# Two decoder layers with sparse experts on one core: gate and up matrices of the last quart sent for before the sixth quart's down matrices

### Which function is being tuned?

```python
def hier_moe(h, w_group, b_group, w_expert, b_expert, w_gate, w_up, w_down):
    ...
    def expert_step(acc, params):
        wg, wu, wd, ge = params
        hh = jax.nn.silu(t @ wg) * (t @ wu)
        return acc + ge[:, None].astype(t.dtype) * (hh @ wd), None

    out, _ = lax.scan(expert_step, jnp.zeros_like(t), (w_gate, w_up, w_down, gates.T))
    return out.reshape(B, S, D)

for layer in range(DEPTH):
    h = rms_norm(x, attn_norm[layer])
    x = x + (even_mixer if layer % 2 == 0 else mla_mixer)(h, ...)
    x = x + hier_moe(rms_norm(x, ffn_norm[layer]), ...)
return rms_norm(x, final_norm)
```

### What does the change do?

Gate and up of quart 7 are issued as soon as gate and up of quart 5 have been used, ahead of down 5, and all three of the last down loads come behind: the order of the loads is gate and up 6, gate and up 7, down 5, down 6, down 7. Down 6 goes into another place (0, that gate and up 6 leave) and so waits for them and not for the products with down 5. On TensorE, ScalarE and VectorE, gate and up of quart 7 come before down of quart 5. The transposed hidden values of quart 7 are kept in xs, since place 0 is now in use. Three loads for layer 1 (kv_up, and gate and up of quart 0) wait for less than before, as their places are free earlier.

```diff
@@ -82,7 +82,7 @@
         w_dn = weights[:, :, :].rearrange("p s (e c n) -> p s e c n", e=LANES, c=FC)
         GU_AT = [[0, 1], [3, 4]]
         DN_AT = 2
-        LAST_KEPT_AT, LAST_DN_AT = 0, 1
+        SEVENTH_DN_AT, LAST_DN_AT = 0, 1
 
         LOW, HIGH, ROOM = range(3)
         DN_HALVES = [(LOW, HIGH), (ROOM, LOW), (HIGH, ROOM)] + 4 * [(LOW, HIGH)]
@@ -122,7 +122,8 @@
         hid = scr[:, 1024:1280].rearrange("p (c f) -> p c f", c=FC)
 
         hidT_kept = room[:, 0:2 * P * KEPT].rearrange("p (r n) -> p r n", r=KEPT)
-        last_kept = weights[:, LAST_KEPT_AT, 0:MAX_ROUNDS * 2 * P].rearrange("p (r n) -> p r n", r=MAX_ROUNDS)
+        last_kept = xs[:, :, :].rearrange("p t (k n) -> p (t k) n", n=2 * P)
+        assert last_kept.shape[1] == MAX_ROUNDS
         hidT = scr[:, 1280:1536].rearrange("p (c s) -> p c s", c=FC)
         comb = scr[:, 1536:1792]
         pick = scr[:, 1792:2048].rearrange("p (t e s) -> p t e s", t=T, e=LANES)
@@ -207,7 +208,7 @@
         gua_loaded = [sem("gate_up_01_loaded_even"), sem("gate_up_01_loaded_odd")]
         gub_loaded = [sem("gate_up_23_loaded_even"), sem("gate_up_23_loaded_odd")]
         dn_loaded = [sem("down_loaded_even"), sem("down_loaded_odd")]
-        dn_last = sem("last_down_right_half")
+        dn_last = [sem("last_down_left_half"), sem("last_down_right_half")]
         gain_loaded, wr_loaded, wr_ready = sem("gain_loaded"), sem("wr_loaded"), sem("wr_ready")
         early_loaded = sem("early_loaded")
         consts, kzero, ident_made = sem("consts"), sem("kzero"), sem("ident_made")
@@ -359,9 +360,11 @@
 
         def downs_landed(l, q):
 
-            of = [[sum(64 if at == ROOM else 32 for at in DN_HALVES[i]) if i < QUARTS - 1 else 64
-                   for i in range(n, QUARTS, 2)] for n in range(2)]
+            of = [[sum(64 if at == ROOM else 32 for at in DN_HALVES[i]) for i in range(n, QUARTS - 1, 2)] for n in range(2)]
             return l * sum(of[q % 2]) + sum(of[q % 2][:q // 2 + 1])
+
+        def dn_place(q):
+            return SEVENTH_DN_AT if q == QUARTS - 2 else DN_AT
 
         block = ctx.enter_context(nc.Block())
 
@@ -403,7 +406,7 @@
                                  down_dram[l, first].rearrange("p c n -> p (c n)")).then_inc(landed, 16)
                     return
                 for e in range(2):
-                    sp.dma_start(w_dn[:, DN_AT, 2 * at + e].rearrange("p c n -> p (c n)"),
+                    sp.dma_start(w_dn[:, dn_place(q), 2 * at + e].rearrange("p c n -> p (c n)"),
                                  down_dram[l, first + e].rearrange("p c n -> p (c n)")).then_inc(landed, 16)
 
             def load_down(l, q):
@@ -412,7 +415,7 @@
 
             def load_last_down(l, q):
 
-                for n, landed in enumerate((dn_loaded[1], dn_last)):
+                for n, landed in enumerate(dn_last):
                     for e in range(LANES):
                         sp.dma_start(w_dn[:, LAST_DN_AT, e, :, 512 * n:512 * n + 512],
                                      down_dram[l, q * LANES + e, :, :, 512 * n:512 * n + 512]).then_inc(landed, 16)
@@ -499,7 +502,7 @@
                 sp.wait_ge(b_done[l], through[1])
                 load_down_half(l, 2, 1)
 
-                for q in range(4, QUARTS):
+                for q in range(4, QUARTS - 2):
                     two_back, one_back = jobs_before(l, q - 2), jobs_before(l, q - 1)
                     sp.wait_ge(a_done[l], one_back)
                     load_gu(l, q, 0, q % 2)
@@ -508,7 +511,17 @@
                     load_down_half(l, q - 1, 0)
                     sp.wait_ge(b_done[l], one_back)
                     load_down_half(l, q - 1, 1)
-                sp.wait_ge(a_done[l], jobs_before(l, QUARTS - 1))
+                through = [jobs_before(l, q + 1) for q in range(QUARTS - 4, QUARTS - 1)]
+                sp.wait_ge(a_done[l], through[0])
+                load_gu(l, QUARTS - 2, 0, 0)
+                load_gu(l, QUARTS - 2, 1, 0)
+                sp.wait_ge(a_done[l], through[1])
+                load_gu(l, QUARTS - 1, 0, 1)
+                load_gu(l, QUARTS - 1, 1, 1)
+                sp.wait_ge(b_done[l], through[0])
+                load_down(l, QUARTS - 3)
+                sp.wait_ge(a_done[l], through[2])
+                load_down(l, QUARTS - 2)
                 load_last_down(l, QUARTS - 1)
 
             experts(0)
@@ -518,9 +531,11 @@
                         od_w_in[0].rearrange("(p c) n -> p c n", c=C))
             load_stream(1, stream_raw[1][:, 0:2 * QH * NH1].rearrange("p (c n) -> p c n", c=2),
                         od_w_q_up[0].rearrange("(c p) n -> p c n", p=P))
+            sp.wait_ge(b_done[0], jobs_before(0, QUARTS - 2))
+            sp.dma_start(kv_up_raw, od_w_kv_up[0]).then_inc(kv_up_loaded, 16)
+            sp.wait_ge(b_done[0], jobs_before(0, QUARTS - 1))
+            load_gu(1, 0, 0, 0)
             sp.wait_ge(b_done[0], jobs_before(0, QUARTS))
-            sp.dma_start(kv_up_raw, od_w_kv_up[0]).then_inc(kv_up_loaded, 16)
-            load_gu(1, 0, 0, 0)
             load_gu(1, 0, 1, 0)
             sp.wait_ge(z1_ready, 2)
             load_w_out(1, od_w_out, 1, 0)
@@ -968,7 +983,7 @@
                 m.then_inc(cT[l], 1)
 
             def dn_halves(q):
-                at = dn_at(DN_AT)
+                at = dn_at(dn_place(q))
                 return [m for half in DN_HALVES[q] for m in (at[0:2], at[2:4], dn_room)[half]]
 
             def down_combine(l, q, job):
@@ -988,13 +1003,13 @@
             def down_combine_last(l, job):
 
                 pe.wait_ge(hidT_sb[l], job + 1)
-                pe.wait_ge(dn_loaded[LAST % 2], downs_landed(l, LAST))
+                pe.wait_ge(dn_last[0], 16 * 4 * (l + 1))
                 down(l, dn_at(LAST_DN_AT), 0)
                 transpose_pick(l, job)
                 pe.wait_ge(comb_sb[l], job + 1)
                 pe.wait_ge(y_a[l], job + 1)
                 combine(l, 0)
-                pe.wait_ge(dn_last, 16 * 4 * (l + 1))
+                pe.wait_ge(dn_last[1], 16 * 4 * (l + 1))
                 down(l, dn_at(LAST_DN_AT), 1)
                 pe.wait_ge(y_d[l], job + 1)
                 combine(l, 1)
@@ -1007,11 +1022,11 @@
                 first6, end6 = jobs_of(pe, l, LAST - 1)
                 with pe.Fori(first6, end6) as job:
                     gather_gate_up(l, LAST - 1, 0, gen, job)
-                with pe.Fori(first5, end5) as job:
-                    down_combine(l, LAST - 2, job)
                 first7, end7 = jobs_of(pe, l, LAST)
                 with pe.Fori(first7, end7) as job:
                     gather_gate_up(l, LAST, 1, gen, job)
+                with pe.Fori(first5, end5) as job:
+                    down_combine(l, LAST - 2, job)
                 with pe.Fori(first6, end6) as job:
                     down_combine(l, LAST - 1, job)
                 with pe.Fori(first7, end7) as job:
@@ -1236,11 +1251,11 @@
                 first6, end6 = jobs_of(act, l, QUARTS - 2)
                 with act.Fori(first6, end6) as job:
                     gathered_and_hidden(l, job, slot_of(job))
-                with act.Fori(first5, end5) as job:
-                    down_out(l, job, slot_of(job))
                 first7, end7 = jobs_of(act, l, QUARTS - 1)
                 with act.Fori(first7, end7) as job:
                     gathered_and_hidden(l, job, slot_of(job, MAX_ROUNDS), last_kept)
+                with act.Fori(first5, end5) as job:
+                    down_out(l, job, slot_of(job))
                 with act.Fori(first6, end6) as job:
                     down_out(l, job, slot_of(job))
                 with act.Fori(first7, end7) as job:
@@ -1597,12 +1612,12 @@
                 first6, end6 = jobs_of(dve, l, QUARTS - 2)
                 with dve.Fori(first6, end6) as job:
                     gathered_and_hidden(l, lanes6, job)
-                with dve.Fori(first5, end5) as job:
-                    down_out(l, lanes5, job)
                 first_pick(l, QUARTS - 1)
                 first7, end7 = jobs_of(dve, l, QUARTS - 1)
                 with dve.Fori(first7, end7) as job:
                     gathered_and_hidden(l, lanes7, job)
+                with dve.Fori(first5, end5) as job:
+                    down_out(l, lanes5, job)
                 with dve.Fori(first6, end6) as job:
                     down_out(l, lanes6, job)
                 with dve.Fori(first7, end7) as job:
```

### What does the profiler show before the change?

How to read it: one execution, slowest core, us unless ns; L and a number is a source line. 1 busy time by engine, 2 the same in 40 slices (tenths; PEclk the granted TensorE clock), 3 DMA queues, 4 the chain that set the end, 5 groups by cost and what they waited for, 6 DMA issues and landing times.

```text
span 697.4 us, 9472 instructions
## 1 busy us (share of the span) xinstructions
PE 622.4 (89%) x3448; PEld 296.7 (43%) x3448; DVE 190.1 (27%) x730; ACT 172.1 (25%) x451; POOL 13.0 (2%) x27
## 2 busy tenths in 40 slices
PE   7999998999966859699999999999999696789895
PEld 3444565454422414153435566465244142344421
DVE  2312367143111101112123566152212120111222
ACT  3010266253101000011123586263111110101113
POOL 3000000000000000000000200000000000000000
PEclk9999999999999889799999999999999897989998
DMA  9797564429999999999999634544899999999992
GB/s 317 243 368 271 204 250 162 201 102 391 383 421 419 420 422 420 423 421 420 411 401 423 255 146 167 242 174 188 279 418 417 414 422 422 422 419 421 421 399 99
DMA packets 55099, 230.42 MB, mean 330 GB/s; under 512 B 12944, under 2 KB 12944, under 8 KB 33808
## 3 DMA queue, kind: packets, MB, share of 16 engines
q1 hardware_dynamic: 54240, 229.74, 82.7%
q10 hardware_dynamic: 816, 0.11, 0.1%
HBM read 228.78 MB, written 1.05 MB: 330 GB/s over the span
## 4 chain that ended last, share of the span: by engine, by line
PE 62%; DMA 29%; SPq 3%; DVE 2%; ACT 2%; issue 2%; ACTq 0%; DVEq 0%
DMA weights<-in_moe_w_down 18%; PE ps L648 10%; PE ps L951 10%; PE ps L746 8%; PE ps L929 8%; DMA xs<-in_moe_w_down 6%; PE ps L957 4%; DMA weights<-in_moe_w_up 4%; PE ps L915 4%; PE ps L695 2%; SPq L388 2%; PE ps L668 2%; PE ps L836 2%; PE ps L694 1%; PE ps L711 1%
## 5 line engine op out<-in xcount | busy, mean ns | idle before, releaser
L929 PE MATMUL ps<-weights,scr 128*32 128x512 f32 x1088 | 122.0, 600 | 3.9 <-DMA weights<-in_moe_w_up 3.9
L951 PE MATMUL ps<-weights,scr 128*32 128x512 f32 x480 | 77.9, 690 | 44.0 <-DMA weights<-in_moe_w_down 28.1
L648 PE MATMUL ps<-weights,room 128*128 128x512 f32 x160 | 71.6, 604 | 0.8 <-DVE room L1349 0.8
L929 PEld LDWEIGHTS ps<-weights,scr 128*32 128x32 f32 x1088 | 34.1, 111 | 78.5 <-issue 76.7
L915 PEld LDWEIGHTS ps<-scr,vh 128*128 128x128 f32 x544 | 63.1, 192 | 9.6 <-issue 7.4
L957 PE MATMUL ps<-scr 128*128 128x512 f32 x136 | 63.4, 607 | 2.7 <-DVE scr L1585 1.6
L915 PE MATMUL ps<-scr,vh 128*128 128x128 f32 x544 | 63.9, 276 | 1.5 <-DVE scr L1548 0.8
L746 PE MATMUL ps<-weights,room 128*128 128x512 f32 x128 | 59.3, 594 | 0.0
L951 PEld LDWEIGHTS ps<-weights,scr 128*32 128x32 f32 x480 | 15.9, 121 | 83.3 <-issue 76.4
L648 PEld LDWEIGHTS ps<-weights,room 128*128 128x128 f32 x160 | 30.5, 194 | 37.1 <-issue 35.7
L1214 ACT ACTIVATE scr<-ps,gcol 128x128 f32<-128x128 f32 x68 | 19.4, 368 | 95.0 <-PE ps L915 95.0
(11 more groups left out here) (224 smaller groups left out, 632.5 us busy)
## 6 DMA issues: line engine op xcount, KB each, us to landing
weights<-in_moe_w_gate SPq DMA_DIRECT2D x56, 1024.0 KB, 14.9
weights<-in_moe_w_up SPq DMA_DIRECT2D x56, 1024.0 KB, 17.5
weights<-in_moe_w_down SPq DMA_DIRECT2D x48, 1024.0 KB, 16.9
weights<-in_ev_w_in SPq DMA_DIRECT2D x5, 2048.0 KB, 10.8
weights<-in_moe_w_down SPq DMA_DIRECT2D x16, 512.0 KB, 15.7
weights<-in_ev_w_out SPq DMA_DIRECT2D x2, 2048.0 KB, 7.4
xs<-in_moe_w_down SPq DMA_DIRECT2D x4, 1024.0 KB, 17.3
weights<-in_moe_w_gate SPq DMA_DIRECT2D x16, 256.0 KB, 6.2
```

The source lines that it names most:

```text
L648: m = mm(ps[4 + i % 4][:, :], hT[:, c, P * t:P * t + P], w[n % 2][:, c, :], start=(c == 0), stop=(c == C - 1), skip_group_check=True)
L929: m = mm(ps[6][SLOTS * e:SLOTS * e + SLOTS, :], xgT[:, c, SLOTS * e:SLOTS * e + SLOTS], w_gu[:, GU_AT[half][e // 2], e % 2, :, c, :], star ...
L951: m = mm(ps[4 + n][SLOTS * e:SLOTS * e + SLOTS, :], hidT[:, c, SLOTS * e:SLOTS * e + SLOTS], dn[e][c][n], start=(c == 0), stop=(c == FC - 1))
```

### How long did it take before?

| | |
|---|---|
| time, median of 3 runs | 698.67 us (698.42 to 703.01) |
| the profiled execution | 699.11 us, its span 697.4 us |
| TensorE (PE) busy | 622.4 us, 89% of the span |
| VectorE (DVE), ScalarE (ACT) busy | 190.1 us, 172.1 us |
| chain that ended last | PE 62%, DMA 29% of the span |
| DMA over the whole span | 230.42 MB, mean 330 GB/s |
| DMA in most slices of the two expert stages | 420 to 423 GB/s |

### What did the forecast say?

The prediction took the stream of weights at about 421 GB/s to bound both expert stages. It added 3.3 us for layer 0 and 0.4 us for layer 1 to 698.7 us, giving 702.4 us, range 699 to 706.

### Did it help?

Change in run time: +1.1%.

The change makes the kernel slower: 707.85 us against 700.52 us, medians of four runs each, a ratio of 1.0112 (estimated over all the runs, so not quite the quotient of the medians) with a 95% interval from 1.0073 to 1.0151. The forecast was 702.4 us with a range of 699 to 706, so the direction was right and the size was not. It was made when the kernel before had three runs with a median of 698.67 us; a fourth moved that to 700.52 us. The profiled execution took 705.06 us, its span 703.3 us, which is 5.9 us over the span before. It is the fastest of the four.

A forecast was written before the change was run, and what follows sets the result against it.

The forecast's parts named there:

- The queue runs empty behind gate and up 6, in both layers: Weight queue, both layers: gate and up 7, waiting for gate and up 5 to be used, replaces down 5 and leaves it empty.
- The gap: 3.3 us and 2.0 us: Weight stream behind gate and up 6: stops 3.3 us in layer 0, 2.0 us in layer 1, including 2 us to restart.
- The issue times, taken from the profile before: Gate and up 7 issue when gate and up 5 are used, 309.18 and 631.65 us; gate and up 6 end 307.9 and 631.7.
- Layer 0 carries its gap in full: Layer 0's end hangs on down 6, which lands 3.3 us later; all behind it moves, +3.3 us, through layer 1's attention.
- Layer 1 has 1.6 us of slack, as TensorE and not the stream was last there; +0.4 us: Layer 1: down 6 weights were there at about 671.6, used at 673.24; now they land at 673.6 us, +0.4 us.
- No term for the clock, the places or the order of the products: Whole kernel: only the two layers' delays were summed; no work removed, last products with down 7 as long as before.
- The sum, 702.4 us, on 698.7: Whole kernel: 698.7 us before, plus 3.3 us for layer 0 and 0.4 us for layer 1, gives 702.4 us.
- If the stream doesn't break, 697 us: Strongest opposing case: issue in time, layer 0 unchanged, layer 1 gains 1.6 us; faster by over 1% had chance 0.04.

### Why was the prediction wrong in its size?

The kernel after took 707.85 us and the kernel before 700.52 us. The main cause is a gap in the stream of weights, once in each layer. (A quart is a group of four experts; gate and up 6, or down 6, are the matrices of quart 6.) The stream sets the pace of the expert stages at 421 GB/s. Before the change, the down matrices of quart 5 already stood in the queue when gate and up of quart 6 ended. The change puts gate and up of quart 7 there, and they may only be sent for once gate and up of quart 5 have been used, which is too late: in the profile after, the engines missed bytes worth 4.3 us in layer 0 (37 GB/s from 306 to 308 us, 57 GB/s from 308 to 310 us) and 4.15 us in layer 1. With gate and up 5 multiplied ahead of down 4, so that the issue came 14 us earlier and the gap closed, the changed kernel took 699.42 us, 0.9999 of the kernel before; the changed kernel as it stands took 706.92 us when measured again, 1.0105 of the kernel before. The same exchange in the old order of loads and products brought no gain (702.75 us, 1.0039 of the kernel before). Issued about 2.2 us later still, the changed kernel took 712.32 us, though a part of this loss came from products at TensorE's lower clock. With both orders put back and all else of the change kept, it took 698.92 us.

Point by point:

- *The queue runs empty behind gate and up 6, in both layers.* Right, and shown.
- *The gap: 3.3 us and 2.0 us.* This is the step that failed. A gap was taken as the time by which the issue of gate and up 7 comes behind the landing of gate and up 6 (1.3 us in layer 0, nothing in layer 1), plus 2 us from an issue until the stream is back. The 2 us came from two final stores, which ended the span 4.4 us after their issue with 2.5 us of data. Loads into the empty queue cost more: gate and up 7 were issued at 308.13 us and landed some 0.2 us before their use at 331.80, 23.4 us for data of 19.9 us, and 23.5 us in layer 1; in a second profile of the changed kernel it was 23.6 us in both layers. So 3.5 to 3.7 us stand in place of the 2 us. With 3.5 us the prediction's own sum would have given +4.8 us and +1.8 us.
- *The issue times, taken from the profile before.* A smaller miss. The landing of gate and up 6 was worked out from the landing of down 4 (287.7 us) and 19.9 us of data: 307.6 us, and 635.0 us in layer 1. Behind it the issue came 0.5 us in layer 0, where 1.3 us was forecast, and 0.6 us in layer 1, where none was. The products with gate and up 5 ended 20.3 us after down 4 was used in both layers, where the kernel before had 21.0 and 19.6 us; the products with down 4 ahead of them ran at TensorE's lower clock for a longer or a shorter time (their first and second 16 records took 3.64 and 2.60 us in layer 0 and 3.20 and 1.92 us in layer 1 of the kernel before, 3.64 and 1.92 us in both layers after). In layer 0 this took back a part of the error by luck, in layer 1 it added to it.
- *Layer 0 carries its gap in full.* Right as a mechanism; the term was 3.3 us and measured 4.15 us (use of down 4 to use of down 6: 59.64 to 63.79 us).
- *Layer 1 has 1.6 us of slack, as TensorE and not the stream was last there; +0.4 us.* The slack is real (4.15 us of gap became 2.65 us on the path), but with the gap at twice the forecast +0.4 us became +2.65 us.
- *No term for the clock, the places or the order of the products.* The places were shown free of cost. In one execution of the changed kernel the products with gate and up 7 ran at full clock (7.07 us, not 8.77) and its span was 704.4 us, no shorter than 703.3. The clock has its part elsewhere, in when gate and up 5 are done with and the issue can go out (the point on the issue times).
- *The sum, 702.4 us, on 698.7.* The two terms, 4.15 + 2.65 = 6.8 us where 3.7 was forecast, account for the 5.9 us between the first two spans with 0.9 us to spare. The second profile of the changed kernel had a gap of 4.7 and 4.5 us by the same count, and medians differ by 7.3 and 7.0 us. The first profile was thus a mild case. The median before also rose from 698.67 to 700.52 us with its fourth run, which by itself accounts for the 1.85 us by which 707.85 us lies above the range.
- *If the stream doesn't break, 697 us.* The kernel in which it did not break took 699.42 us, the time of before. In its profile layer 1 did give time back, 89.74 us from the use of down 3 to that of down 6 against 91.11 us before, and layer 0 took 0.5 us more (89.86 against 89.40 us); the whole time shows no gain, and what took it back stays open.

Where the 3.5 us come from can be read from the stream of the changed kernel by the microsecond (length, busy time and count of the five engines, granted clock, DMA share, GB/s):

```profile
306.00:307.00 1.00, 1.00 (x12) 0.26 (x8) 0.00 (x0) 0.00 (x0) 0.00 (x0) 1.00 0.12 49
307.00:308.00 1.00, 1.00 (x12) 0.13 (x4) 0.00 (x0) 0.00 (x0) 0.00 (x0) 1.00 0.06 25
308.00:309.00 1.00, 1.00 (x6) 0.30 (x2) 0.44 (x1) 0.38 (x1) 0.00 (x0) 1.00 0.00 0
309.00:310.00 1.00, 0.91 (x5) 0.47 (x4) 0.65 (x3) 0.18 (x1) 0.00 (x0) 1.00 0.90 115
310.00:311.00 1.00, 0.72 (x4) 0.22 (x2) 0.00 (x0) 0.19 (x1) 0.00 (x0) 1.00 0.95 393
```

The first packets moved 1.0 us after the issue at 308.13 us, and by the bytes full rate was back 1.6 us after it. At the other end the 16 DMA engines did not run out of work together: the rate fell from 304.5 us on, a share of 0.06 to 0.12 is the work of one or two of them, and the last packet ended at 308.07 us. The bytes missed are as many as if the whole stream had stopped at 305.5 us, 2.1 us ahead of the landing worked out above. So a gap begins where the rate falls, not where a wait for the landing ends, and 1.6 and 2.1 us make up the 3.5 to 3.7 us. The Trainium skill, DMA: Bandwidth & Descriptors, section Anatomy of one DMA — SWDGE (gpsimd) path, gives about 2.0 us of fixed time for a DMA issued by GpSimd, most of it completion behind the last byte. These loads are issued by SyncE, and this trace differs: the last landing was recorded at 308.56 us, 0.5 us behind the last packet (0.5 us in layer 1 too).

### What carries over to other kernels?

Where a stream of loads sets the pace, look at each load for the event that allows its issue, and compare that with the moment when the rate ahead of it begins to fall, not when the last load is seen to land. Here, by estimate from the 3.5 to 3.7 us above, the issue had to come that long before the landing of what stands ahead; no run tried an issue just in time. A load whose place comes free late belongs behind one that can already be sent for. Before a queue is reordered, move the work that frees the late place forward, into a wait that is there anyway, and measure that move by itself too.

### What did the runs show of the hardware?

- The size of the gap seems to follow TensorE's clock some 20 us ahead of it; two profiles of the changed kernel argue for it, no run isolates it. After the wait for down 4 the clock is at its lower level of 1.2 GHz (0.52 granted from 288 to 292 us): the first 16 records of the products with down 4 took 3.64 us, against 1.92 us at 2.4 GHz. In the first profile of the changed kernel the second 16 were back at 1.92 us, in the second they took 2.30 us, and the products with gate and up 5 ended 20.3 and 20.7 us after down 4 was used. The gap was 4.3 us in the one and 4.7 us in the other; in layer 1 it was 20.3 and 20.8 us, and 4.15 and 4.5 us. In the kernel before, the same slow records (2.60 us) stood ahead of the same products and left no trace in the stream (406 to 434 GB/s from 304 to 312 us), since down 5 was in the queue.
- The wait of an engine can slow the work behind it. In the kernel with the later issue, TensorE waited 5.94 us for gate and up 7, and the products behind took 9.74 us (0.54 granted) where the full clock takes 7.07 us.
- With gate and up 7 sent for in three portions of smaller loads, these loads of 256 and 512 KB, with runs of 2 and 4 KB for each partition by the kernel's shapes, moved at 225 to 369 GB/s in stretches where the engines' share was 0.8 to 1.1, against 421 GB/s for matrices of 1 MB. The Trainium skill, DMA: Bandwidth & Descriptors, section Bandwidth, advises DMAs of 1 MB or more, from loads issued by GpSimd; this trace agrees for loads issued by SyncE. But the last down loads of the kernel before, 512 KB in runs of 2 KB, moved at 386 to 388 GB/s (672 to 680 us). So neither size nor run length alone gives the rate of the pieces, and what slowed them stays open.
